# First large expert gathered from unsorted positions, small experts gathered inside their pair, place tables on 32 partitions

### What does this kernel compute?

```python
logits = xt @ w_router + b_router
top_p, top_e = lax.top_k(softmax(logits), 2)       # 264 tokens, 2 experts each
top_p = top_p / sum(top_p)
for e in range(8):                                 # tokens sorted by expert
    xs = xt[tokens of e]                           # gather
    ys = (silu(xs @ w_gate[e]) * (xs @ w_up[e])) @ w_down[e]
    out[tokens of e] += ys * top_p                 # scatter ("place")
x = x + g_f * out
y = rmsnorm(x, norm_out)
```

### What does the change do?

- GpSimd makes the large part of the pick matrices of the first pair from `pm`, the positions before they are sorted by expert (expert 0 is first in both orders). TensorE gathers three of four banks of the first large expert before it waits for the flags, then the fourth, then turns `pm_sorted`; eight filler matmuls (`keep_on(8)`) are gone.
- The gather in the down phase takes 160 columns (large) instead of 224. The small expert is gathered into bank 7 inside its own pair, after four of the eight steps of the large gate, and ScalarE copies it to `xg`.
- `posb` and `wgtb` are spread to 32 partitions instead of 128, and each place table is made by four operations of 32 partitions instead of one of 128.
- ScalarE copies the first gather before it issues the store of the positions.

```diff
--- before.py
+++ after.py
@@ -157,6 +157,7 @@
 GATE_BANKS = {"large": (0, 1, 4, 5, 6), "small": (2, 3)}
 OUT_BANKS = {"large": (4, 5, 6), "small": (7,)}
 GATHER_BANKS = (0, 1, 2, 3)
+SMALL_BANK = 7
 PLACE_BANKS = ((0, 1, 2, 3), (4, 5, 6, 7))
 TAIL_BANKS = (0, 1, 2, 3, 4, 5)
 
@@ -650,6 +651,11 @@
             g.iota(slot_row[:, WIDE:BOTH].bitcast(I32), [[1, SMALL]], base=1, channel_multiplier=0).then_inc(on("slots_i"), 1)
             pool.wait_ge(on("slots_i"), 2)
             g.tensor_copy(slot_row, slot_row.bitcast(I32)).then_inc(on("slots_ready"), 1)
+            pool.wait_ge(on("slots_ready"), 1)
+            pool.wait_ge(on("positions_masked"), 1)
+            for t in range(3):
+                ins = g.tensor_scalar(pick[t][:, 0:WIDE], slot_row[:, 0:WIDE], pm[:, t, 0:1], None, ALU.is_equal)
+            ins.then_inc(on("pick_ready"), 1)
 
 
         @block.scalar
@@ -831,10 +837,13 @@
 
                 for b in GATHER_BANKS:
                     act.wait_ge(on("gathered"), p * 4 + (b + 1))
-                    src = bank[b][:, 0:2 * BOTH].rearrange("p (t n) -> p t n", t=2)
-                    a.activation(xg[:, 2 * b:2 * b + 2, :], src, ACT.Copy).then_inc(on("xg_ready"), 1)
+                    src = bank[b][:, 0:2 * WIDE].rearrange("p (t n) -> p t n", t=2)
+                    a.activation(xg[:, 2 * b:2 * b + 2, 0:WIDE], src, ACT.Copy).then_inc(on("xg_ready"), 1)
 
             def pair_scalar(p, j, groups):
+                act.wait_ge(on("small_gathered"), p + 1)
+                a.activation(xg[:, :, WIDE:BOTH], bank[SMALL_BANK][:, 0:DT * SMALL].rearrange("p (t n) -> p t n", t=DT),
+                             ACT.Copy).then_inc(on("small_xg_ready"), 1)
                 for s in range(2):
                     for role, n in zip(ROLES, groups):
                         most, half = MOST[role], HALVES[role][s]
@@ -860,14 +869,14 @@
                 landed(f"new_c_sample{j}")
             act.dma_start(new_c_prompt[0, 0], new_c_rows[0:CTX, 0, :]).then_inc(on("new_stored"), 16)
             act.dma_start(new_c_sample[0, :, CTX - 1, :], new_c_rows[0:NS, 1, :]).then_inc(on("new_stored"), 16)
+            take_batch(0)
             act.wait_ge(on("pmT_ready"), 1)
             act.dma_start(pm_rows, pmT[:]).then_inc(on("pm_rows_stored"), 16)
-            take_batch(0)
             act.wait_ge(on("pm_rows_stored"), 16)
             for i, dst in enumerate((posb, wgtb)):
                 spread = pm_rows[i * NE:(i + 1) * NE, :].rearrange("e n -> (e n)").unsqueeze(0)
-                act.dma_start(dst.rearrange("p e n -> p (e n)"),
-                              spread.to_broadcast([P, NE * NT])).then_inc(on("tables_spread"), 16)
+                act.dma_start(dst[0:GRP].rearrange("p e n -> p (e n)"),
+                              spread.to_broadcast([GRP, NE * NT])).then_inc(on("tables_spread"), 16)
             act.wait_ge(on("flags_ready"), 1)
             passes = act.value_load(flag[0:1, 2 * NE:2 * NE + 1], min_val=1, max_val=2)
             with act.Fori(0, passes) as ps:
@@ -1143,8 +1152,9 @@
             link(v.reciprocal(stat[:], stat[:]))
             src = wait_bank("positions")
 
-            link(v.scalar_tensor_tensor(pm[:, :, 0:NE], src[:, 0:3 * NE].rearrange("p (t e) -> p t e", e=NE), 1.0,
-                                        mask[:], ALU.add, ALU.mult))
+            v.scalar_tensor_tensor(pm[:, :, 0:NE], src[:, 0:3 * NE].rearrange("p (t e) -> p t e", e=NE), 1.0,
+                                   mask[:], ALU.add, ALU.mult).then_inc(on("positions_masked"), 1)
+            dve.wait_ge(on("positions_masked"), 1)
             v.tensor_tensor(pm[:, :, NE:2 * NE], pr[:], wide3, ALU.mult)
             empty("positions", v.tensor_copy(keys[:, 1, :], src[:, 3 * NE:4 * NE]))
             landed("positions")
@@ -1180,16 +1190,22 @@
             link(v.tensor_tensor(pos_tab[:, :, NE:2 * NE], pm_sorted[:, :, 0:NE],
                                  caps[:].unsqueeze(1).to_broadcast([P, 3, NE]), ALU.subtract))
 
-            def pick_matrix(p):
+            def pick_large(p):
 
                 for t in range(3):
-                    for r, here in enumerate((slice(0, WIDE), slice(WIDE, BOTH))):
-                        ins = v.tensor_scalar(pick[t][:, here], slot_row[:, here], pos_tab[:, t, bass.ds(p * 2 + r, 1)], None,
-                                              ALU.is_equal)
+                    ins = v.tensor_scalar(pick[t][:, 0:WIDE], slot_row[:, 0:WIDE], pos_tab[:, t, bass.ds(p * 2, 1)], None,
+                                          ALU.is_equal)
                 ins.then_inc(on("pick_ready"), 1)
 
+            def pick_small(p):
+
+                for t in range(3):
+                    ins = v.tensor_scalar(pick[t][:, WIDE:BOTH], slot_row[:, WIDE:BOTH], pos_tab[:, t, bass.ds(p * 2 + 1, 1)],
+                                          None, ALU.is_equal)
+                ins.then_inc(on("small_pick_ready"), 1)
+
             dve.wait_ge(on("slots_ready"), 1)
-            pick_matrix(0)
+            pick_small(0)
             empty("turned", v.tensor_copy(pmT[:], wait_bank("turned")[0:2 * NE, 0:NT]))
             landed("turned")
             dve.sem_inc(on("pmT_ready"), 1)
@@ -1204,12 +1220,18 @@
                 for r, (role, n) in enumerate(zip(ROLES, groups)):
                     i = j * 2 + r
                     for g in range(n):
-                        v.scalar_tensor_tensor(place[r * MOST["large"] + g], posb[:, bass.ds(i, 1), :].rearrange("p o n -> p (o n)"),
-                                               slot_col[:, r, bass.ds(pass_now[0], 1), g:g + 1].rearrange("p a b -> p (a b)"),
-                                               wgtb[:, bass.ds(i, 1), :].rearrange("p o n -> p (o n)"),
-                                               ALU.is_equal, ALU.mult).then_inc(on("place_ready"), step_of(g, n, MOST[role]))
+                        for q in range(QUAD):
+                            ins = v.scalar_tensor_tensor(place[r * MOST["large"] + g][q * GRP:(q + 1) * GRP, :],
+                                                         posb[0:GRP, bass.ds(i, 1), :].rearrange("p o n -> p (o n)"),
+                                                         slot_col[0:GRP, r, bass.ds(pass_now[0], 1), g:g + 1]
+                                                         .rearrange("p a b -> p (a b)"),
+                                                         wgtb[0:GRP, bass.ds(i, 1), :].rearrange("p o n -> p (o n)"),
+                                                         ALU.is_equal, ALU.mult)
+                        ins.then_inc(on("place_ready"), step_of(g, n, MOST[role]))
                 dve.wait_ge(on("gathered"), p * 4 + 4)
-                pick_matrix(p + 1)
+                pick_large(p + 1)
+                dve.wait_ge(on("small_gathered"), p + 1)
+                pick_small(p + 1)
                 for s in range(2):
                     for role, n in zip(ROLES, groups):
                         most, half = MOST[role], HALVES[role][s]
@@ -1557,32 +1579,46 @@
 
             pe.wait_ge(emptied[0], bank_total[0])
             keep_on(10)
+            for bk in range(6):
+                pe.wait_ge(emptied[bk], bank_total[bk])
+
+            ring_flat = ring[:].rearrange("p s n -> p (s n)")
+            L, S = MOST["large"], MOST["small"]
+
+            def gather(p, banks=GATHER_BANKS):
+
+                pe.wait_ge(on("pick_ready"), p + 1)
+                for b in banks:
+                    for i in range(2):
+                        d = 2 * b + i
+                        for t in range(3):
+                            ins = t_.matmul(bank[b][:, i * WIDE:(i + 1) * WIDE], h_rows[:, t, d * P:(d + 1) * P],
+                                            pick[t][:, 0:WIDE], start=(i == 0 and t == 0), stop=(t == 2),
+                                            skip_group_check=True)
+                    ins.then_inc(on("gathered"), 1)
+
+            def gather_small(p):
+
+                pe.wait_ge(on("small_pick_ready"), p + 1)
+                pe.wait_ge(emptied[SMALL_BANK], bank_total[SMALL_BANK])
+                pe.wait_ge(on("x_updated"), p * DT + DT)
+                for d in range(DT):
+                    for t in range(3):
+                        ins = t_.matmul(bank[SMALL_BANK][:, d * SMALL:(d + 1) * SMALL], h_rows[:, t, d * P:(d + 1) * P],
+                                        pick[t][:, WIDE:BOTH], start=(d == 0 and t == 0), stop=(t == 2),
+                                        skip_group_check=True)
+                ins.then_inc(on("small_gathered"), 1)
+
+            gather(0, GATHER_BANKS[:3])
+            pe.wait_ge(on("flags_ready"), 1)
+            passes = pe.value_load(flag[0:1, 2 * NE:2 * NE + 1], min_val=1, max_val=2)
+            gather(0, GATHER_BANKS[3:])
             pe.wait_ge(on("pm_ready"), 1)
             b = claim("turned")
             for t, (c0, n) in enumerate(TILES):
                 ins = turn(b[0:2 * NE, c0:c0 + n], pm_sorted[0:n, t, :], n)
```

(29 more changed lines are left out.)

### Where does the old version spend its time?

One profiled execution on the slowest core, in us unless ns is written; L12 is line 12 of the kernel. 1 busy time (PEld: TensorE's weight loads), 2 busy tenths in 40 slices (PEclk: granted clock), 3 DMA queues, 4 the chain that ended last, 5 costly groups with the idle time before them and its releaser, 6 DMA issues.

```text
span 1340.0 us, 27732 instructions
## 1 busy us (share of the span) xinstructions
PE 1262.7 (94%) x12378; PEld 738.0 (55%) x12379; DVE 215.3 (16%) x595; ACT 121.9 (9%) x245; POOL 23.5 (2%) x113
## 2 busy tenths in 40 slices
PE   7899999999998889879889999998999998999996
PEld 3777788877885723226533446663333763442664
DVE  0298200000005501010020202002101002010002
ACT  2201310000002310000001000000000000000002
POOL 1000100000001000000000000000000000000000
PEclk9999999999999989879899999998999999999998
DMA  9999575656436389999999999899999999999992
GB/s 334 408 403 392 209 268 209 206 179 227 164 116 251 118 334 412 419 420 424 420 417 418 384 419 422 313 389 415 412 418 420 424 418 417 417 419 419 423 418 104
DMA packets 87885, 462.23 MB, mean 345 GB/s; under 512 B 8747, under 2 KB 12119, under 8 KB 52663
## 3 DMA queue, kind: packets, MB, share of 16 engines
q1 hardware_dynamic: 85937, 456.41, 85.3%
q10 hardware_dynamic: 1814, 3.85, 0.8%
HBM read 458.94 MB, written 2.24 MB: 344 GB/s over the span
## 4 chain that ended last, share of the span: by engine, by line
PE 81%; DMA 11%; issue 3%; DVE 2%; ACT 1%; POOL 1%; SPq 0%; DVEq 0%; ACTq 0%; POOLq 0%
PE bank L1622 31%; PE bank L1389 25%; PE bank L1647 15%; DMA ring<-in_w_exp_down_dram 8%; DMA ring<-in_w_exp_up_dram 4%; PE bank L1579 4%; PE bank L1358 2%; PE bank L1661 1%; PE bank L1282 1%; DVE xT L949 0%; PE bank L1514 0%; ACT MIX L882 0%; DVE BIG L421 0%; PE bank L1525 0%; PE bank L1342 0%
## 5 line engine op out<-in xcount | busy, mean ns | idle before, releaser
L1622 PE MATMUL bank<-ring,HT 128*32 128x512 f32 (+1 forms) x5120 | 502.6, 553 | 35.3 <-issue 19.9
L1622 PEld LDWEIGHTS bank<-ring,HT 128*32 128x32 f32 x5120 | 185.5, 112 | 349.5 <-issue 306.5
L1389 PE MATMUL bank<-HT,ring 128*128 128x264 f32 x1024 | 232.8, 389 | 2.5 <-POOL HT L621 2.5
L1389 PEld LDWEIGHTS bank<-HT,ring 128*128 128x128 f32 x1024 | 195.0, 191 | 42.8 <-issue 10.3
L1647 PE MATMUL bank<-ring,hid_t 128*32 128x256 f32 x2560 | 149.6, 381 | 2.4 <-DMA ring<-in_w_exp_down_dram 2.4
L1647 PEld LDWEIGHTS bank<-ring,hid_t 128*32 128x32 f32 x2560 | 86.3, 111 | 58.1 <-issue 8.3
L1389 PE MATMUL bank<-BIG,ring 128*128 128x264 f32 x480 | 107.3, 386 | 0.0
L1389 PEld LDWEIGHTS bank<-BIG,ring 128*128 128x128 f32 x480 | 91.3, 190 | 15.4
L1647 PE MATMUL bank<-ring,COND 128*32 128x256 f32 x1344 | 78.4, 388 | 4.8 <-DMA ring<-in_w_exp_down_dram 4.8
L1221 DVE TENSOR_TENSOR bank<-bank,hid_t 128x512 f32<-128x512 f32 (+1 forms) x22 | 13.9, 630 | 388.4 <-PE bank L1622 388.4
L1647 PEld LDWEIGHTS bank<-ring,COND 128*32 128x32 f32 x1344 | 43.7, 112 | 37.2 <-DMA ring<-in_w_exp_down_dram 8.0
(11 more groups left out here) (224 smaller groups left out, 504.8 us busy)
## 6 DMA issues: line engine op xcount, KB each, us to landing
ring<-in_w_exp_gate_dram SPq DMA_DIRECT2D x64, 1024.0 KB, 17.4
ring<-in_w_exp_up_dram SPq DMA_DIRECT2D x64, 1024.0 KB, 17.5
ring<-in_w_exp_down_dram SPq DMA_DIRECT2D x64, 1024.0 KB, 22.2
ring<-in_w_ada_dram SPq DMA_DIRECT2D x48, 1024.0 KB, 13.4
ring<-in_w_exp_gate_dram SPq DMA_DIRECT2D x64, 768.0 KB, 16.1
ring<-in_w_exp_up_dram SPq DMA_DIRECT2D x64, 768.0 KB, 16.6
ring<-in_w_exp_down_dram SPq DMA_DIRECT2D x32, 1536.0 KB, 21.9
ring<-in_w_in_dram SPq DMA_DIRECT2D x10, 1024.0 KB, 25.6
```

The lines of the kernel that those rows point to most:

```text
L1389: ins = t_.matmul(banks_of[label][:, 0:NT], w[:, k, f * P:(f + 1) * P], src(k0 + k), start=(k0 + k == 0), stop=(k0 + k == k_tiles - 1))
L1622: ins = t_.matmul(bank[GATE_BANKS[role][g]][i * GRP:(i + 1) * GRP, 0:cols], xg[:, k, c0:c0 + GRP], w[:, :, i * cols // QUAD:(i + 1) * cols ...
```

### What were the times without the change?

| | |
|---|---|
| median of 3 runs | 1340.33 us (1338.91 to 1340.57) |
| the profiled execution | 1342.06 us, its span 1340.0 us |
| mean granted TensorE clock | 0.976 of full |
| PE busy | 1262.7 us (94%), 12378 instructions |
| DVE busy | 215.3 us (16%) |
| ACT busy | 121.9 us (9%) |
| DMA | 462.23 MB, mean 345 GB/s |
| chain that ended last | PE 81%, DMA 11%, issue 3%, DVE 2% |

### What was expected?

The weight stream was taken to bound the first and fourth pairs, TensorE the second. Terms of -10 (earlier stream and smaller tables), +2.6 and -2.7 us gave about -10 us: 1330.5 us, range 1325 to 1337 us.

### What happened to the run time?

The edit hardly moved the run time (+0.33%).

| | before | after |
|---|---|---|
| median of 9 runs | 1340.33 us | 1344.03 us (1340.96 to 1348.4) |
| ratio, 95% interval | | 1.0033 [1.0019, 1.0047] |
| profiled execution, its span | 1342.06, 1340.0 us | 1344.91, 1343.2 us |
| bytes moved | 462.23 MB | 460.62 MB |

What follows compares the result with a forecast made beforehand.

Steps and rivals of the forecast that it cites:

- The start of the experts: At the start of the loop: experts start near 469 us instead of 477.8 us, with the first gather from unsorted positions.
- 6 us of the stream's hole come back: Weight stream, first pair: slices below 420 GB/s, as TensorE frees no slots, lose 7.5 us; 6 of them return.
- 1.6 MB of tables are 3.8 us at the stream's rate: Table spread: three quarters of 2 x 1056 KB go, 1.6 MB, saving 3.8 us at 420 GB/s.
- Each pair pays 2.6 us, the first has slack, the third is absorbed: TensorE's gathers: large 6.6 us plus small 5.3 us, +2.6 us per pair; only the second pays, the stream absorbs the third's.
- The last gather gives back 2.7 us behind the last wait: Last gather, only large and behind the stream's last wait: -2.7 us.
- The rival named for slower: Start unmoved, set by loading the loop's code; small gather costs 9.28 us in pairs two to four: about 1350 us; slower 0.06.

### Why was the prediction wrong?

**The main cause.** The kernel got slower because the small expert's gather was taken out of the joint one and put inside the pair. With the joint gather put back and all the rest of the change kept, the kernel took 1339.33 us instead of 1344.03 us, ratio to the kernel before 0.9999 [0.9989, 1.0009] instead of 1.0033. With a third of the small gather's matmuls, which leaves all but the first 128 of the 264 tokens out of the small experts, the kernel took 1329.06 us, with twice as many 1364.86 us; the time follows the dose in direction, but not at one rate, since the waits at which the pairs change and the start of the loop moved as well.

It costs in two ways. First, TensorE has more to do. The small gather is 48 instructions of 64 columns and takes 5.50 us, 115 ns each, while taking the 64 columns away from the joint gather gives back only 2.56 us of 9.28 us, 0.83 ns for each column of an instruction; at that rate 64 columns would be 53 ns. The Trainium skill, page "TensorE: Matmul & The Clock Gate", section "LDWEIGHTS (loading the stationary operand)", gives a weight load columns/1.2 ns; for 128 columns that is 107 ns, or an estimated 5.1 us for 48 loads. The trace agrees, with 5.50 us: by this the loads set the pace of the narrow gather, and not its 64 columns. No run varied the loads by themselves.

Second, it stands where the ring of streamed weights is full, so that TensorE frees no room in it meanwhile. The stream from 900 to 960 us, in slices of 1.5 us, of the changed kernel with joint gathers and then of the changed kernel, whose small gather runs from 928.97 to 934.47 us:

```profile
GB/s 415 431 415 423 422 416 418 401 434 404 426 414 397 437 426 426 410 421 415 415 431 426 431 415 404 410 421 419 426 401 426 422 404 426 406 418 422 414 422 418
```

```profile
GB/s 240 426 431 410 426 437 408 423 401 426 418 429 393 430 406 418 429 433 399 421 431 344 98 0 126 371 382 366 295 399 322 410 306 437 404 429 397 434 418 430
```

The slices at 344, 98, 0, 126 and those up to 295 GB/s lose 4.9 us. The slots free up late, and the fourth pair, which waits for the stream, sees it: in the trace the changed kernel's last down load lands at 1322.9 us, while before the down phase ran unstalled and ended at 1319.5 us. How much of the loss is the longer matmul time and how much the place was not separated: no run had the narrow gather at another place.

**The start of the experts: right.** Forecast near 469 us, it came at 469.72 us; 2.0 us of GpSimd's picks, 6.77 us of gather and an issue gap of 5.85 us were each as said.

**"6 us of the stream's hole come back": failed.** Between the last load that the ring has room for and the first room that TensorE makes, the weight stream has a hole. The step held that an earlier start of the experts would close it. The experts start 8.1 us earlier, but what is missing against 420 GB/s between 469 and 520 us fell only from 7.6 to 6.7 us: the small gather at 482 us opened a new hole. With a third of that gather it was 3.2 us. The mechanism itself exists: with the early gather alone on the kernel before, the start came 2.3 us earlier, 3.3 us of the hole closed, and the kernel gained about 2.5 us (ratio 0.9981 [0.9971, 0.9991]).

**"1.6 MB of tables are 3.8 us at the stream's rate": failed.** With the smaller tables alone on the kernel before, it took 1340.37 us, ratio 1.0012 [1.0003, 1.0021], and the hole grew from 7.6 to 10.7 us. A second pair of kernels, both with the early gather, shows the same. First with the large tables (experts start at 475.54 us), then with the small ones (475.19 us), 460 to 520 us in slices of 1.5 us:

```profile
GB/s 164 381 410 433 401 447 406 429 396 417 381 240 237 281 417 373 339 240 366 339 360 382 415 426 426 431 426 431 404 416 415 416 430 414 414 425 401 422 410 422
```

```profile
GB/s 365 426 412 426 414 434 412 425 396 373 250 152 28 5 120 317 393 410 404 410 415 410 350 382 371 388 339 306 388 425 431 418 430 422 430 400 430 414 414 426
```

The hole is 4.3 us with the large tables and 8.0 us with the small ones. Here the tables move while the ring is full and TensorE has not yet made room in it; taking bytes away there only moves idle time. The quarters of the place tables gained nothing either; that they cost the 1.6 us is not shown, as their part was not run apart from the spread.

**"Each pair pays 2.6 us, the first has slack, the third is absorbed": size of the matmuls right, places wrong.** The matmuls add 2.94 us for the 2.6 us forecast (5.50 for 5.3, 6.72 for 6.6). What failed is the slack of the first pair. It does wait for weights later, at 531, 568, 607 and 633 us, but an interruption at 482 us, with the ring full, delays those very loads. With the small gather doubled, the stream stood still in five slices, and pair 1 from its first gate matmul to its end took 200.5 us instead of 193.9 us. Slack of an engine that waits for a stream is no slack at the moment in which that stream waits for the engine. The changed kernel thus starts 5.5 us earlier than with joint gathers (469.72 against 475.19 us) and ends pair 1 level with it (663.62 against 663.98 us). The third pair absorbs nothing either: in the traces the changed kernel is 4.7 us behind the one with joint gathers at the end of pair 2, 7.4 us at the end of pair 3 and 8.1 us at the end of pair 4.

**"The last gather gives back 2.7 us behind the last wait": failed.** The last gather did shrink, from 9.28 to 6.72 us. But before it stood behind the stream's last wait, and in the changed kernel a wait of 27.71 us for a load, landing at 1322.9 us, comes behind it; the shorter gather only makes that wait longer.

**The sum.** By the ratios to the kernel before: the early gather alone -2.5 us (0.9981), the smaller tables alone +1.6 us (1.0012), both together -0.1 us (0.9999), the small gather in the pair +4.6 us on top (1.0033 - 0.9999). Forecast were -6, -3.8 and about 0. The -2.5 us are for a start 2.3 us earlier, since that kernel gathers the small part ahead of the loop too; the rest of the changed kernel's lead of 8.1 us is inside the +4.6 us.

**The rival named for slower** had the narrow gather at the full 9.28 us and an unmoved start. Neither was so; the kernel was slower for a reason that the prediction held and priced too low.

**Open.** In the traces the changed kernel lags the one with joint gathers by more (5.7 us of span) than the ratios do. Part is the start of pair 2: an issue gap of 3.97 us against 2.01 us. With a third of the small gather TensorE is idle there for 0.63 us and no issue gap stands on the chain; with the gather doubled the gap is 2.50 us, and the start of the loop itself moved by 5.4 us. What sets these gaps was not tried, and they do not simply grow with the number of instructions in the pair. So a part of what is booked to the small gather may be its effect on these gaps and not its matmuls.

### What carries over to other kernels?

Splitting a wide matmul into a wide and a narrow one is not priced by columns: here the narrow one took 5.50 us for 64 columns, and 2.56 us were given back. In a kernel that streams weights through a ring, look at the stream's rate at the very moment at which work is inserted or bytes are removed. Here, where it was already idle with a full ring, removed bytes were worth nothing, and work that kept TensorE from freeing slots was paid even in a pair that waits for the stream afterwards. Of the kernels that compute everything, the one with the early gather alone is the only one that measured faster than before, by 0.2%.

### What did the runs show of the hardware?

**Narrow matmuls.** In these float32 gathers, at the full granted clock and each instruction with a stationary operand of 128 columns of its own, 224 columns took 193 ns (9.28 us / 48), 160 columns 140 ns and 64 columns 115 ns.

**The clock where pairs change.** TensorE's granted clock differs between kernels where the pairs change. The first 10 us of the second pair's gates, first of the changed kernel, where TensorE had been idle for 6.03 us before them, then of the kernel with a third of the small gather, idle for 0.63 us (stretch, its length, busy time of PE, PEld, DVE, ACT and POOL, granted clock, DMA share, GB/s):

```profile
672.60:682.60 10.00, 10.00 (x68) 2.88 (x72) 9.61 (x21) 0.00 (x0) 0.00 (x0) 0.70 1.00 409
```

```profile
666.40:676.40 10.00, 10.00 (x96) 3.83 (x100) 7.34 (x19) 0.00 (x0) 0.00 (x0) 1.00 1.02 416
```

0.70 is a mean over time at the lower of its two levels (1.2 of 2.4 GHz) and time at the higher: 68 matmul instructions ran in these 10 us instead of 96, and the first 160 instructions of the gates took 20.31 us instead of 17.37 us. In the kernel before, after 3.35 us of idle time, the mean was 0.83; with joint gathers put back, after 4.07 us, 0.70; with the tables' part alone, after 4.46 us, 0.83. So behind a wait at a pair switch up to 3 us more were lost, and not in proportion to the wait. These 3 us are not net, for the clock was low at another place in the kernel with a third of the small gather, in the 40 place matmuls just ahead of the switch. The first line is the changed kernel's, the second that of the kernel with a third of the small gather:

```profile
664.05:666.56 2.51, 2.51 (x40) 1.95 (x40) 1.76 (x7) 1.27 (x1) 0.00 (x0) 1.00 1.02 424
```

```profile
661.67:665.76 4.09, 4.09 (x40) 3.02 (x40) 1.95 (x8) 1.28 (x1) 0.00 (x0) 0.60 1.01 421
```

There it lost 1.6 us, which leaves 1.4 us. And as the mean is 0.70 both in the changed kernel and with joint gathers put back, the clock does not explain the difference between those two.
